# Column products of the second modulation inside the attention, and the router's products of tile one ahead of tile two's transposes

### What does this kernel compute?

```python
for l in range(DEPTH):
    mod = (c_act @ w_ada[l] + b_ada[l])[:, None, :]
    sh1, sc1, g1, sh2, sc2, g2 = jnp.split(mod, 6, axis=-1)
    u = layer_norm(x) * (1.0 + sc1) + sh1
    ...
    # u @ w_in, latent attention, mLSTM, convolution, differential attention
    mix = jnp.concatenate([y_a, y_b, y_c, y_d], axis=-1) @ w_out[l]
    x = layer_norm(DN_ALPHA * x + g1 * mix) * ln1_g[l] + ln1_b[l]

    u2 = layer_norm(x) * (1.0 + sc2) + sh2
    ffn = grouped_moe(u2, w_router, b_router, w1[l], w3[l], w2[l])
    x = layer_norm(DN_ALPHA * x + g2 * ffn) * ln2_g[l] + ln2_b[l]
```

### What was edited?

The 16 column products leave their place behind tile one's transposes. Eight stand ahead of the scores of map 7 and eight ahead of those of map 11, with 8 moving columns of ones instead of 32, in the free columns 384 to 511 of bank 3. VectorE copies them to `mcol` while it handles map 11. The router's products of a tile directly follow its transposes, and the low part of tile one (`norm_low(0)`) moves behind the normalisation of tile two.

```diff
--- before.py
+++ after.py
@@ -51,6 +51,7 @@
 GW = 256
 N_EXP, N_GRP = 16, 4
 MOD_W = 32
+COL_W, COLS_AT = 8, 384
 F_EXP = 256
 ALPHA = (2 * DEPTH) ** 0.25
 LN_EPS = 1e-5
@@ -930,8 +931,9 @@
 
             def mod_columns(cols, b):
 
-                V.tensor_copy(mcol[:, cols, 0, :], bank[b][:, 0:KC * MOD_W:MOD_W])
-                V.tensor_scalar(mcol[:, cols, 1, :], bank[b][:, KC * MOD_W:2 * KC * MOD_W:MOD_W], 1.0, None, ALU.add).then_inc(mcol_ready, 1)
+                c0, w = (0, MOD_W) if cols == 0 else (COLS_AT, COL_W)
+                V.tensor_copy(mcol[:, cols, 0, :], bank[b][:, c0:c0 + KC * w:w])
+                V.tensor_scalar(mcol[:, cols, 1, :], bank[b][:, c0 + KC * w:c0 + 2 * KC * w:w], 1.0, None, ALU.add).then_inc(mcol_ready, 1)
                 dve.wait_ge(*Y(mcol_ready, cols + 1))
 
             def rotate(src, dst, heads, dst_heads=None):
@@ -1210,6 +1212,9 @@
                 for m in range(NMAP + 2):
                     if m < 12:
                         dve.wait_ge(*Y(s_done, m + 1))
+                        if m == 11:
+                            dve.wait_ge(*Y(cols2, 1))
+                            mod_columns(1, 3)
                         V.tensor_reduce(nmax[:, m, 0:1], bank[m % 4][:, 0:P], AX.X, ALU.max, negate=True)
                         V.tensor_reduce(nmax[:, m, 1:2], bank[m % 4][:, P:384], AX.X, ALU.max, negate=True).then_inc(max_ready, 1)
                     elif m < NMAP:
@@ -1265,14 +1270,10 @@
                     for half in range(2):
                         statistics(t, half)
                     variance(t)
-                    if t == NT - 1:
-                        dve.wait_ge(*Y(cols2, 1))
-                        mod_columns(1, 7)
-                        norm_low(0)
                     dve.wait_ge(*Y(rstd_ready, 4 + 2 * t))
                     normalise(t).then_inc(xn_ready, 1)
-                    if t == NT - 1:
-                        nc.vector.sem_inc(ln1_used, 1)
+                nc.vector.sem_inc(ln1_used, 1)
+                norm_low(0)
                 evict_x(4, 1, 1)
                 up_low(l, 0)
                 norm_low(1)
@@ -1566,9 +1567,14 @@
                     c0 = 5 * D + q * 256
                     pe.matmul(bank[5][:, 256:512], ones, mod_acc[:, c0:c0 + 256], start=True, stop=True).then_inc(rows_g, 1)
 
-            def columns_2():
-                mod_col(7, 3, 0)
-                mod_col(7, 4, 1).then_inc(cols2, 1)
+            def columns_2(j):
+
+                for k in range(KC):
+                    c0 = (3 + j) * D + k
+                    mm = pe.matmul(bank[3][:, COLS_AT + (j * KC + k) * COL_W:COLS_AT + (j * KC + k + 1) * COL_W],
+                                   mod_acc[:, c0:c0 + KC * (P - 1) + 1:KC], ones[:, 0:COL_W], start=True, stop=True)
+                if j == 1:
+                    mm.then_inc(cols2, 1)
 
             def scores(m):
 
@@ -1584,6 +1590,8 @@
                     q, k = dT[r, j // 4, :], dT[r, 2 + j // 4, :]
                     dst = bank[j % 4]
                     pe.wait_ge(*Y(p_act, m - 3))
+                    if j % 4 == 3:
+                        columns_2(j // 4)
                 else:
                     h = m - 12
                     r = slice(DV * (h % 2), DV * (h % 2) + DV)
@@ -1839,9 +1847,6 @@
                 for t in range(NT):
                     pe.wait_ge(*Y(xn_ready, t + 1))
                     turn_x(4, t)
-                    if t == 0:
-                        columns_2()
-                for t in range(NT):
                     router(t).then_inc(logits, 1)
                 count_tokens()
                 sort_tokens()
```

### What does the profiler show before the change?

How to read it: one execution, slowest core, us unless ns; L and a number is a source line. 1 busy time by engine, 2 the same in 40 slices (tenths; PEclk the granted TensorE clock), 3 DMA queues, 4 the chain that set the end, 5 groups by cost and what they waited for, 6 DMA issues and landing times.

```text
span 833.4 us, 9541 instructions
## 1 busy us (share of the span) xinstructions
PE 708.9 (85%) x3616; PEld 563.4 (68%) x3618; DVE 564.0 (68%) x820; ACT 309.9 (37%) x469; POOL 36.4 (4%) x33
## 2 busy tenths in 40 slices
PE   1389997979868999999957999797986889999991
PEld 1389985758866566666547998575886756666660
DVE  6798965467676776666489996455367677664527
ACT  0155334311423544445215543431133355445420
POOL 3000000000100000000110000000010000000001
PEclk9589999989759999999957999999985999999996
DMA  9979959203215999999763991940011489998811
GB/s 352 377 250 360 330 175 376 105 0 127 68 34 188 324 391 376 394 360 359 254 223 110 383 333 51 345 160 1 1 51 51 144 313 392 386 376 305 285 68 53
DMA packets 81125, 192.38 MB, mean 231 GB/s; under 512 B 10408, under 2 KB 42408, under 8 KB 81068
## 3 DMA queue, kind: packets, MB, share of 16 engines
q1 hardware_dynamic: 75240, 184.73, 60.9%
q10 hardware_dynamic: 5832, 6.94, 2.6%
HBM read 190.60 MB, written 1.05 MB: 230 GB/s over the span
## 4 chain that ended last, share of the span: by engine, by line
PE 77%; DVE 12%; issue 5%; ACT 2%; DMA 2%; POOL 1%; ACTq 0%; POOLq 0%; SPq 0%; DVEq 0%
PE bank L1734 14%; PE bank L1760 12%; PE bank L1479 10%; PE bank L1739 7%; PE bank L1477 7%; PE bank L1670 7%; PE bank L1443 3%; PE bank L1794 1%; PE bank L1607 1%; PE bank L1617 1%; DMA ada_open<-in_w_ada 1%; PE bank L1713 1%; DVE e_lo L999 1%; DVE us_rest L1356 1%; PE bank L1642 1%
## 5 line engine op out<-in xcount | busy, mean ns | idle before, releaser
L999 DVE TENSOR_TENSOR e_lo<-e_ring,e_hi 128x2048 fp32r<-128x2048 f32 x64 | 146.6, 2290 | 76.3 <-ACT e_hi L641 76.2
L641 ACT ACTIVATE e_hi<-e_ring 128x2048 fp32r<-128x2048 f32 x64 | 122.1, 1907 | 42.2 <-PE bank L1670 42.2
L1760 PE MATMUL bank<-e_ring,hT 128*128 128x512 f32 x256 | 115.3, 593 | 2.3 <-ACT hT L830 2.3
L1734 PE MATMUL bank<-e_hi,us_hi 128*128 128x512 f32 x256 | 103.4, 404 | 5.7 <-DVE us_lo L1361 5.7
L1734 PE MATMUL bank<-e_hi,us_lo 128*128 128x512 f32 x256 | 100.5, 392 | 0.0
L900 DVE SCALAR_TENSOR_TENSOR mod_acc<-ada_ring,c_col,mod_acc 128x1024 f32<-128x1024 f32 x59 | 74.2, 1280 | 19.9 <-DMA ada_ring<-in_w_ada 19.5
L1760 PEld LDWEIGHTS bank<-e_ring,hT 128*128 128x128 f32 x256 | 48.1, 189 | 51.1 <-issue 49.1
L1479 PE MATMUL bank<-w_hi,u_hi 128*128 128x256 f32 (+2 forms) x224 | 64.5, 288 | 8.7 <-DVE u_lo L1018 7.2
L1739 PE MATMUL bank<-e_lo,us_hi 128*128 128x512 f32 x256 | 69.4, 393 | 0.0
L1479 PE MATMUL bank<-w_lo,u_hi 128*128 128x256 f32 (+2 forms) x224 | 63.9, 285 | 0.0
L1479 PE MATMUL bank<-w_hi,u_lo 128*128 128x256 f32 (+2 forms) x224 | 63.8, 285 | 0.0
(11 more groups left out here) (267 smaller groups left out, 1234.4 us busy)
## 6 DMA issues: line engine op xcount, KB each, us to landing
e_ring<-in_w SPq DMA_DIRECT2D x128, 512.0 KB, 6.1
e_ring<-in_w SPq DMA_DIRECT2D x32, 1024.0 KB, 7.9
ada_ring<-in_w_ada SPq DMA_DIRECT2D x59, 512.0 KB, 8.1
w_ring<-in_w_in SPq DMA_DIRECT2D x20, 1024.0 KB, 8.4
ada_open<-in_w_ada SPq DMA_DIRECT2D x37, 512.0 KB, 9.0
w_ring<-in_w_out SPq DMA_DIRECT2D x8, 1024.0 KB, 5.4
w_ring<-in_w_in SPq DMA_DIRECT2D x2, 1056.0 KB, 6.5
ln_gb<-in_ln_g ACTq DMA_DIRECT2D x4, 512.0 KB, 5.6
```

Source lines behind the costliest of these rows:

```text
L641: nc.scalar.activation(e_hi[slot][:], e_ring[E_RAW[c % len(E_RAW)]][:], ACT.Copy).then_inc(e_hi_ready, 1)
L999: V.tensor_tensor(e_lo[slot][:], e_ring[slot][:], e_hi[E_HIGH[c % len(E_HIGH)]][:].bitcast(F32), ALU.subtract).then_inc(e_lo_ready, 1)
L1734: pe.matmul(dst, u[:, h * KC // 2 + k, cols], hi[:, :, k, :], start=(h == 0 and k == 0 and q == 0), stop=False)
L1760: mm = pe.matmul(bank[banks[half]][:, :], hT[:, c * P:(c + 1) * P], w[:, c, half * 512:(half + 1) * 512], start=(start and c == 0), stop=( ...
```

### How fast was the old version?

| | us |
|---|---|
| time, median of 3 | 840.38 (837.81 to 860.49) |
| time of the profiled execution | 835.24 |
| its span | 833.4 |
| PE busy | 708.9 (85%) |
| DVE busy | 564.0 (68%) |
| ACT busy | 309.9 (37%) |

### What was expected?

TensorE was taken to bound the attention, VectorE the path from output projection to routing. Two layers of 7.6 us added less 1.85 us saved gave 11.5 us on 840.4: 851.9 us, predicted as 852, range 842 to 860.

### Did it help?

Run time went up by 5.5%.

The kernel became slower: 884.58 us (median of 10 runs) against 838.03 us, a ratio of 1.055 (95% interval 1.053 to 1.058). That is 46 us, four times the 11.5 us of the prediction's sum and outside its range. The profiled execution took 883.11 us, with a span of 881.3 us.

What follows compares the result with a forecast made beforehand.

Steps and rivals of the forecast that it cites:

- 7.6 us of products per layer: In the attention: the 16 moved column products, in two bursts, lengthen it by about 7.6 us a layer.
- 1.85 us off the way to the routing: Between output projection and routing: tile two's normalisation no longer waits in VectorE's queue, giving back 1.85 us a layer.
- eight moving columns were no faster than 32: In the moved products: eight columns instead of 32 save nothing, since the strided weight load sets the pace.
- the rival in which their loads hide under the attention's own matmuls: In the attention: weight loads run under its streaming, only the 3.7 us gain remains, 836.7 us; no separate chance given.
- VectorE's split of the second weight chunk: Before the routing: it ends together with the score, so moving the router's products out of the queue gains little.
- a risk of "a few us for each burst": In the attention: a clock fall there would cost a few us for each burst; not in the sum.

### Why was the prediction wrong?

**What it had right.** The prediction added 7.6 us of products per layer to the attention, took 1.85 us off the way to the routing, and came to 852 us; the kernel took 884.6 us. The direction was right. The 16 products cost 3.87 + 3.79 = 7.66 us a layer inside the attention, where 7.6 was predicted, and eight moving columns were no faster than 32 (that the strided weight load is the reason, as the prediction had it, is not shown); the rival in which their loads hide under the attention's own matmuls did not come about. The way from the output projection to the sort became 1.91 and 1.89 us shorter per layer, where 1.85 was predicted, and for the reason given: the normalisation of tile two follows its reciprocal standard deviation (`rstd`) at once, and VectorE's split of the second weight chunk, not the router, sets the routing's start.

**The term that failed.** The prediction put the clock outside its sum, as a risk of "a few us for each burst", and gave it little weight in the range. The lower clock is the main cause of the measured outcome: some 15.5 us a layer. The granted clock fell from 1.00 to 0.50 (from 2.4 to 1.2 GHz) towards the end of the first burst of products and stayed there for some 55 us, through nearly all that was left of the maps, in both layers; a differential map then takes 4.22 us instead of 2.37. The attention grew by 23.06 and 23.29 us, of which 7.66 are the products and the rest, 15.4 to 15.6, is put down to the slower clock. Twice 23.2, less twice 1.9, is 42.6 of the 47.9 us between the two profiled spans.

**How it is known.** With the columns put back in their old place and the rest of the change kept, the attentions took 52.9 us again, at clock 1.00 through the maps, and the kernel 844 us. With two dense matmuls of zeros behind each product the clock stayed at 1.00 through the maps, the attentions took 62.8 us instead of 75.9, and the kernel took 856 us (one execution), 29 less than the changed one, although TensorE had more to do. With 16 dense matmuls behind the second burst alone the clock was back at their end and the remaining maps ran at full pace, though the kernel's total, 883 us in its one execution, did not gain from it: other stages were slower there, for a reason that stays open. So the loss hangs on the clock. The clock fell where the products stood bare among the maps and held where dense matmuls stood between them, so neither their time in the queue nor their loads alone brought it down. Which property of the products does was not tried; nor was the old width of 32 columns inside the attention, though the clock fell in the old burst with 32 columns too.

**What was misjudged.** The profile before already showed the clock at 0.50 in the second half of the old burst, with TensorE busy throughout. There it hurt little, because the engine waited 2.31 us for VectorE next; and taking the burst away did not keep the clock there: after the change TensorE is idle in that place from 247 to 252 us, and the clock falls as well (1.00 from 247 to 249, 0.50 from 251). The prediction took a fall to be over soon after its cause. In this kernel the maps held the full clock where they began with it (some 40 us at 1.00 before the change, from 134 to 174 us) but did not win it back (some 55 us at 0.50 after it, from 157 to 211.5 us). It returned only behind the last scores, while the last maps' transposes and value products ran. Spreading the products, two ahead of each of eight maps, did not help: 887 us, with the clock down during the third pair. No placing of the bare products inside the maps that was run here kept the clock.

The Trainium skill's page "TensorE: Matmul & The Clock Gate", section "Part 1: The HAM clock gate (the "warmup" mystery)", says that the throttled state is the default and that "activity releases the throttle". The return at the end of the dense matmuls agrees with it, but not all activity did that here: from 160 to 204 us after the change TensorE is busy all the time by its records, and the clock stays at 0.50. Its advice in the section "Why this matters for your kernels" speaks of idle gaps as what costs the clock. The fall behind the output projection, with TensorE idle from 247 to 252 us, agrees with it; but in the attention TensorE was busy for 4.00 of 4.00 us by its records in the stretches around the fall, so an engine without a gap lost the clock too, and the measurement decides.

**The new order alone** is no gain. With the columns in their old place it made the way to the sort 1.93 us longer, because tile one's router products, waiting for the columns, then stood ahead of tile two's transposes; the kernel's 844 us (ratio 1.005, 0.999 to 1.010) are not clearly more than before.

**What stays open.** 5.39 us of the difference between the profiled executions arose ahead of the first scores of layer one, before any changed instruction. The input projection there ran partly at a lower clock (0.79 and 0.52 in the stretches from 55 to 60 and from 60 to 65 us, against 1.00 in the kernel before). The kernel with the products spread over eight maps had its first scores at 133.34 us, the one with the columns put back at 138.32 and the two with added dense matmuls at 139.08 and 138.68, so this does not follow the moved products; its cause was not tried.

### What carries over to other kernels?

Ask of every piece of work that moves into a TensorE-bound stage not only how long it takes but whether the stage keeps its clock with it and could win it back: here 7.7 us of products cost 23 us of attention. A full busy digit does not answer that, but the granted clock beside it does, and a place where the same instructions already lose the clock is a warning. Products with few moving columns belong where TensorE would wait anyway, as in the kernel before; if they must go elsewhere, dense matmuls among them are cheaper than the lost clock (62.8 us of attention with them, 75.9 without), though here dearer than the old place (856 us against 841).

### What did the runs show of the hardware?

- The same maps ran at either clock for 40 to 55 us: at 1.00 where they began so, at 0.50 where the clock had fallen. It came back at the end of 4.39 us of dense bf16 matmuls put among them, and otherwise only behind the last scores.
- The clock fell both with TensorE busy by its records (in the moved products, 156 to 160 us) and with it idle (behind the output projection, 249 to 251 us).
- The products' pace does not follow the clock: eight took 3.87 us mostly at 1.00 and 3.79 us at 0.50, and 16 took 7.71 us with 32 columns, 7.66 with 8. Their weights are read at a stride of 32 bytes. The Trainium skill's page "SBUF — State Buffer", section "Door 1: The DMA port swizzle", says that each access that crosses to a new 16-byte line pays a penalty. The steady pace would fit that: the maps' value products, with unstrided 128 by 128 fp32 weights, start every 0.22 us at clock 1.00 and every 0.43 us at 0.50, where a column product takes 0.48 us at either. But a stride as such does not hold the pace at one clock: a tile's eight transposes, which read their tokens at the same stride, took 1.05 us at 1.00 and 1.97 us at 0.50. No run here had the same products without the stride.
